# A hybrid decoder layer on eight cores: the last value tile through the inputs instead of its projection

### What does this kernel compute?

```python
def reference(x, w_in, conv_w, w_out, ln_gain, ln_bias):
    h_res = x
    for layer in range(DEPTH):
        proj = jnp.einsum('bsd,de->bse', h_res, w_in[layer])
        b_c, c_c, h_c, z_c, q, k, v, z_a = jnp.split(proj, 8, axis=-1)
        conv_out = jax.nn.silu(z_c) * _short_conv(b_c, c_c, h_c, conv_w[layer])
        attn_out = jax.nn.silu(z_a) * _stick_breaking_attention(q, k, v)
        mix = jnp.concatenate([conv_out, attn_out], axis=-1)
        sub = jnp.einsum('bse,ed->bsd', mix, w_out[layer])
        h_res = _layer_norm(DEEPNORM_ALPHA * h_res + sub, ln_gain[layer], ln_bias[layer])
    return h_res
# attention, per head, strictly causal:
#   z = q.k / sqrt(d)
#   w[t,s] = sigmoid(z[t,s]) * prod over s<j<t of (1 - sigmoid(z[t,j]))
#   o[t] = sum over s of w[t,s] * v[s]
```

### What does the change do?

The values of tile 3 are not projected any more (four units `v`, two of each head group). The x of the tile, which lies with the features on the partitions, is turned over by eight DMA transposes, so that the tokens lie on the partitions. Eight new units `y`, one for each 128 features, multiply it with the attention weights of steps 0 to 3, for all 8 heads and the 64 late tokens. The result is split into high and low parts, and `late_output` multiplies the value weights with it, in steps 5 and 7, into the same accumulator as the values of the later steps. The weights of steps 0 to 3 are kept in the value tile's room; the values matmuls of steps 0 to 3 are gone. The four values units ahead of step 0 are now those of tile 2, three key units of tile 2 stand there as well, and the loads, the places of the absorbed queries and the number of fill pieces in the first 16 halves are set anew.

```diff
--- before.py
+++ after.py
@@ -107,21 +107,25 @@
...
-UNITS_PRE = [("v", 0, 3, 0), ("v", 1, 3, 0), ("v", 0, 3, 1), ("v", 1, 3, 1), ("v", 0, 2, 0), ("q", 0), ("q", 1), ("k", 0, 2),
-             ("k", 1, 2)]
-FILL = [('k', 2, 2),
-          ('k', 3, 2),
+UNITS_PRE = [("v", 0, 2, 0), ("v", 1, 2, 0), ("v", 0, 2, 1), ("v", 1, 2, 1), ("k", 0, 2), ("q", 0), ("q", 1), ("k", 1, 2),
+             ("k", 2, 2)]
+FILL = [('k', 3, 2),
           ('bz', 0),
           ('bz', 1),
-          ('v', 1, 2, 0),
           ('k', 0, 1),
+          ('y', 0),
+          ('y', 1),
+          ('y', 2),
+          ('y', 3),
           ('bz', 2),
           ('k', 1, 1),
-          ('v', 0, 2, 1),
-          ('v', 1, 2, 1),
+          ('y', 4),
+          ('y', 5),
+          ('y', 6),
+          ('y', 7),
+          ('bz', 3),
           ('za', 0),
-          ('bz', 3),
           ('v', 0, 1, 1),
@@ -152,7 +156,7 @@
...
-HALF_PIECES = [3, 9, 2, 2, 5, 7, 1, 8, 3, 11, 4, 6, 9, 8, 12, 10, 4, 11, 4, 6, 6, 5, 4, 16, 7, 10, 3, 16, 6, 7, 6, 10, 0, 10, 2, 9, 2, 5, 7, 10, 2, 7, 2, 6, 1, 11, 0, 1]
+HALF_PIECES = [3, 9, 2, 0, 5, 6, 1, 6, 8, 26, 4, 6, 20, 19, 12, 5, 4, 11, 4, 6, 6, 5, 4, 16, 7, 10, 3, 16, 6, 7, 6, 10, 0, 10, 2, 9, 2, 5, 7, 10, 2, 7, 2, 6, 1, 11, 0, 1]
 LATER = {('bz', 3): 3, ('v', 1, 2, 1): -2, ('v', 1, 2, 0): 1, ('v', 0, 1, 1): 2, ('v', 0, 2, 1): 1, ('bz', 1): 2, ('h', 3): -1, ('k', 0, 0): 2, ('bz', 0): 1, ('za', 0): 2, ('k', 2, 2): 3, ('v', 0, 1, 0): -1, ('k', 3, 1): 1, ('k', 1, 1): -1, ('h', 2): -1, ('c', 1): -1, ('h', 1): 1, ('o', 0): 2, ('c', 3): -1, ('c', 2): 1, ('o', 1): -2, ('k', 1, 2): 1, ('bz', 2): -1, ('v', 0, 0, 0): -1}
@@ -194,7 +198,7 @@
...
-HI_UNITS = [u for u in range(NU) if UNITS[u][0] in "qkv"]
+HI_UNITS = [u for u in range(NU) if UNITS[u][0] in "qkvy"]
@@ -214,9 +218,10 @@
...
 LAST_CHUNKS = list(range(CHUNKS + HP, 2 * CHUNKS))
-TOP = NKT - 1
+TOP = NKT - 2
+ABSORBED_TILE = NKT - 1
 SIDE_BY_SIDE = 4
-FIRST_BLOCKS = range(NTB - SUB, NTB)
+FIRST_BLOCKS = range(TOP * SUB, (TOP + 1) * SUB)
 PARTS = [slice(0, 2), slice(2, 4), slice(4, DCH)]
@@ -250,6 +255,8 @@
...
                         for i, part in enumerate(PARTS)]
+    if kind == "y":
+        return [(0, [])]
     if kind == "za":
@@ -285,27 +292,29 @@
...
 SPLITS = {
-    -45: [('x', 15, 0), ('w', 6, 0, 0), ('w', 6, 1, 0), ('x', 14, 0), ('w', 6, 2, 0), ('w', 6, 3, 0), ('x', 13, 0), ('x', 12, 0), ('x', 15, 1), ('w', 6, 0, 1), ('w', 6, 1, 1), ('x', 14, 1), ('w', 6, 2, 1), ('w', 6, 3, 1), ('x', 13, 1), ('x', 12, 1), ('x', 15, 2), ('w', 6, 0, 2), ('w', 6, 1, 2), ('x', 14, 2), ('w', 6, 2, 2), ('w', 6, 3, 2), ('x', 13, 2)],
-    -40: [('x', 12, 2), ('x', 11, None)],
-    -35: [('x', 10, None), ('own', 0)],
-    -30: [('own', 1), ('own', 2), ('own', 3)],
+    -45: [('x', 11, 0), ('w', 6, 0, 0), ('w', 6, 1, 0), ('x', 10, 0), ('w', 6, 2, 0), ('w', 6, 3, 0), ('x', 9, 0), ('x', 8, 0), ('x', 11, 1), ('w', 6, 0, 1), ('w', 6, 1, 1), ('x', 10, 1), ('w', 6, 2, 1), ('w', 6, 3, 1), ('x', 9, 1), ('x', 8, 1), ('x', 11, 2), ('w', 6, 0, 2), ('w', 6, 1, 2), ('x', 10, 2), ('w', 6, 2, 2), ('w', 6, 3, 2), ('x', 9, 2)],
+    -40: [('x', 8, 2), ('w', 5, 0, None)],
+    -35: [('own', 0), ('own', 1)],
+    -30: [('own', 2), ('own', 3)],
     -25: [('w', 4, 0, None), ('w', 4, 1, None)],
-    -20: [('w', 4, 2, None), ('w', 4, 3, None), ('w', 5, 0, None), ('w', 5, 1, None)],
-    -15: [('w', 5, 2, None), ('w', 5, 3, None), ('x', 9, None), ('x', 8, None)],
+    -20: [('w', 4, 2, None), ('w', 4, 3, None), ('w', 5, 1, None)],
+    -15: [('w', 5, 2, None), ('w', 5, 3, None), ('x', 15, None)],
+    -10: [('x', 14, None), ('x', 13, None)],
+    -5: [('x', 12, None)],
     0: [('w', 3, 0, None)],
     1: [('w', 0, 0, None)],
-    2: [('x', 7, None)],
-    4: [('x', 6, None)],
+    4: [('x', 7, None)],
+    5: [('x', 6, None)],
     6: [('x', 5, None)],
...
     17: [('w', 3, 2, None)],
-    25: [('w', 7, 0, None)],
-    28: [('w', 7, 1, None)],
-    31: [('w', 3, 3, None)],
-    34: [('w', 0, 3, None)],
+    25: [('w', 3, 3, None)],
+    28: [('w', 0, 3, None)],
+    31: [('w', 7, 0, None)],
+    34: [('w', 7, 1, None)],
     35: [('x', 2, None)],
...
@@ -420,8 +429,9 @@
...
 WARM_UP = 10
-KQ_PLACES = [(NPRE - 2, 3), (NPRE - 2, 4), (NPRE - 1, 3), (NPRE - 1, 4)]
-N_FIRST = LOAD["w", G_K, 0, None]
+LATE_OUTPUT_STEPS = (5, 7)
+KQ_PLACES = [(NPRE - 2, 3), (NPRE - 1, 0), (NPRE - 1, 2), (NPRE - 1, 3)]
+N_FIRST = LOAD["w", G_Q, 2, None]
 ROW_LOADS = NL
@@ -470,6 +480,10 @@
...
         kq_lo = parts[:, :, :, BANK:WIDE]
+        absorbed_hi, absorbed_lo = (v_all[:, ABSORBED_TILE, i, :, :].rearrange("p s c -> p (s c)")
+                                    .rearrange("p (n h t) -> p n h t", n=ABSORBED, t=LATE) for i in range(2))
+        xn_hi = k_all[:, 0, :, :, :].rearrange("p i a t -> p (i a t)").rearrange("p (c s d) -> p c s d", s=SUB, c=DCH)
+        xn_lo = v_all[:, 0, :, :, :].rearrange("p i s c -> p (i s c)").rearrange("p (c s d) -> p c s d", s=SUB, c=DCH)
         KT_SLOTS = [KV_SLOTS + pair for pair in range(PAIRS)]
...
@@ -536,6 +552,10 @@
...
+        def values_until(n):
+            return n - ABSORBED + 1
         def bank_of(u):
@@ -596,6 +616,19 @@
...
+        def weight_places(n):
+            if n < ABSORBED:
+                return tuple(t[:, n, :, STEPS[n][2]:LATE] for t in (absorbed_hi, absorbed_lo))
+            return tuple(seen(t[:, n % 2, :], n) for t in (wt_hi, wt_lo))
+        def y_place(c, part):
+            c %= DCH // 2
+            if c < 2:
+                return k_all[:, 1, part, HP + c, :].rearrange("p (r t) -> p r t", r=2)
+            return v_all[:, 1, part, 2 * (c - 2):2 * (c - 2) + 2, HW:2 * HW]
         def output_of(dims, n):
@@ -631,6 +664,8 @@
...
                 return k_hi[:, unit[2], unit[1], :], k_lo[:, unit[2], unit[1], :]
+            if kind == "y":
+                return y_place(unit[1], 0), y_place(unit[1], 1)
             _, g, t, half = unit
@@ -678,7 +713,15 @@
...
                         .then_inc(keys_turned[pair], 16)
-            for i in range(N_EARLY_LOADS, NL):
+            for i in range(N_EARLY_LOADS, N_EARLY_LOADS + RAW):
+                load(sync, i)
+            sync.wait_ge(split_done, N_EARLY_LOADS)
+            for c in range(0, DCH, 2):
+                for place, t in ((xn_hi, xt_hi), (xn_lo, xt_lo)):
+                    sync.dma_start_transpose(place[:, c:c + 2, :, :].rearrange("p c s d -> p (c s) d"),
+                                             t[:, ABSORBED_TILE % X_TILES, c:c + 2, :].rearrange("p c t -> p (c t)"))\
+                        .then_inc(x_turned, 16)
+            for i in range(N_EARLY_LOADS + RAW, NL):
                 load(sync, i)
@@ -739,6 +782,14 @@
...
                 prods = []
+                if kind == "y":
+                    c = unit[1]
+                    for n in reversed(range(ABSORBED)):
+                        s = STEPS[n][1] % SUB
+                        hi, lo = weight_places(n)
+                        for m, (a, b) in enumerate(((xn_hi, hi), (xn_hi, lo), (xn_lo, hi))):
+                            prods.append((n, a[:, c, s, :], b, n == ABSORBED - 1 and m == 0, n == 0 and m == 2))
+                    return prods
                 if kind == "k":
@@ -771,7 +822,15 @@
...
                     pe.wait_ge(proj_free[bank(u)], taken(former))
+                if unit == ("y", 0) and piece == 0:
+                    pe.wait_ge(wtl_done, ABSORBED)
+                    pe.wait_ge(x_turned, 16 * DCH)
                 for i, (cols, lhs, rhs, start, stop) in enumerate(prods[first:end], first):
+                    if unit[0] == "y":
+                        last = mm(bank_of(u)[:, :].rearrange("p (h t) -> p h t", t=LATE)[:, :, STEPS[cols][2]:LATE],
+                                  lhs, rhs, start=start, stop=stop, skip_group_check=True)
+                        continue
                     if unit == ("o", 0) and i % 3 == 0:
@@ -803,6 +862,7 @@
...
                 b = STEPS[n][1]
+                pe.wait_ge(split_done, splits_before(x_loads(b)))
                 if n < 2:
@@ -879,6 +939,21 @@
...
+            def late_output(part):
+                u = UNITS.index(("y", DCH // 2 * (part + 1) - 1))
+                pe.wait_ge(proj_free[bank(u)], taken(u))
+                for c in range(DCH // 2 * part, DCH // 2 * (part + 1)):
+                    y_hi, y_lo = (y_place(c, i) for i in range(2))
+                    for a, y in ((w_hi, y_hi), (w_lo, y_hi), (w_hi, y_lo)):
+                        for pair in range(PAIRS):
+                            for parity in range(2):
+                                last = mm(o_acc[head_rows(parity), pair * PART + PART - LATE:(pair + 1) * PART],
+                                          a[:, W_SLOT["w", G_V, pair], c, head_rows(parity)],
+                                          y[:, parity, pair * LATE:(pair + 1) * LATE],
+                                          start=False, stop=False, skip_group_check=True)
+                last.then_inc(late_output_done, 1)
```

(41 more changed lines are left out.)

### Where does the old version spend its time?

How to read it: one execution, slowest core, us unless ns; L and a number is a source line. 1 busy time by engine, 2 the same in 40 slices (tenths; PEclk the granted TensorE clock), 3 DMA queues, 4 the chain that set the end, 5 groups by cost and what they waited for, 6 DMA issues and landing times.

```text
span 316.7 us, 7704 instructions; the slowest of 8 cores (314.9 to 316.7 us)
## 1 busy us (share of the span) xinstructions
PE 304.7 (96%) x3350; PEld 213.2 (67%) x3350; DVE 216.7 (68%) x341; ACT 188.9 (60%) x259; POOL 49.9 (16%) x49
## 2 busy tenths in 40 slices
PE   7999979999999999999999999999999999999991
PEld 3878854564488775888875687575875587874440
DVE  3669883456579648455657876697869898877076
ACT  4668753254388555545645788966677667566221
POOL 2000000010011102202101120232221312422203
PEclk9999998999999999999999999999999999999997
DMA  5999999807344202115412434042124151000003
GB/s 148 286 320 323 331 185 174 253 2 207 126 113 156 68 2 71 66 66 135 135 70 82 150 104 132 2 135 66 68 68 138 64 135 67 2 2 0 2 0 134
DMA packets 20866, 36.32 MB, mean 115 GB/s; under 512 B 10080, under 2 KB 12128, under 8 KB 20832
## 3 DMA queue, kind: packets, MB, share of 16 engines
q1 hardware_dynamic: 20544, 35.57, 38.5%
q10 hardware_dynamic: 288, 0.26, 0.2%
HBM read 32.68 MB, written 1.05 MB: 106 GB/s over the span
## 4 chain that ended last, share of the span: by engine, by line
PE 81%; DMA 8%; DVE 5%; SPq 3%; ACT 1%; issue 1%; DVEq 0%
PE proj L778 58%; DMA v_all<-in_x_blocks_dram 5%; PE arg L866 4%; PE arg L816 4%; PE arg L840 4%; PE o_acc L897 4%; DMA k_all<-in_x_blocks_dram 3%; SPq L660 3%; PE sums L852 2%; PE arg L945 2%; DVE xt_lo L1153 1%; PE arg L798 1%; DVE stats L1359 1%; DVE raw L1355 1%; DVE raw L1369 1%; ACT xt_hi L974 1%
## 5 line engine op out<-in xcount | busy, mean ns | idle before, releaser
L1420 POOL TENSOR_TENSOR parts<-wt,parts 128x640 f16<-128x640 f32 (+11 forms) x24 | 39.6, 1650 | 226.5 <-ACT parts L1056 226.5
L778 PE MATMUL proj<-w_hi,xt_hi 128*128 128x256 f16 x224 | 61.2, 273 | 1.3 <-DVE w_lo L1153 1.3
L778 PE MATMUL proj<-w_lo,xt_hi 128*128 128x256 f16 x224 | 61.1, 273 | 0.0
L778 PE MATMUL proj<-w_hi,xt_lo 128*128 128x256 f16 x224 | 61.1, 273 | 0.0
L778 PE MATMUL proj<-xo_hi,w_hi 128*128 128x256 f16 (+1 forms) x192 | 53.3, 278 | 0.0
L778 PE MATMUL proj<-xo_lo,w_hi 128*128 128x256 f16 (+1 forms) x192 | 53.2, 277 | 0.0
L778 PE MATMUL proj<-xo_hi,w_lo 128*128 128x256 f16 (+1 forms) x192 | 53.2, 277 | 0.0
L1153 DVE SCALAR_TENSOR_TENSOR w_lo<-raw,w_hi 128x1024 f16<-128x1024 f32 (+2 forms) x33 | 35.9, 1092 | 9.5 <-ACT w_hi L974 9.1
L1228 DVE SCALAR_TENSOR_TENSOR sp<-sums,sp 1x160 f32<-1x160 f32 (+10 forms) x84 | 27.6, 328 | 17.1 <-PE sums L852 16.2
L778 PE MATMUL proj<-xt_hi,w_hi 128*128 128x512 f16 x96 | 37.0, 385 | 1.9 <-DVE xt_lo L1153 1.9
L1038 ACT ACTIVATE parts<-sp 128x640 f16<-128x640 f32 (+11 forms) x24 | 19.4, 807 | 31.8 <-DVE sp L1228 27.7
(11 more groups left out here) (139 smaller groups left out, 527.7 us busy)
## 6 DMA issues: line engine op xcount, KB each, us to landing
raw<-in_w_blocks_dram SPq DMA_DIRECT2D x22, 512.0 KB, 3.8
raw<-in_x_blocks_dram SPq DMA_DIRECT2D x8, 512.0 KB, 3.5
raw<-in_w_out_dram SPq DMA_DIRECT2D x8, 512.0 KB, 3.5
k_all<-in_w_blocks_dram SPq DMA_DIRECT2D x4, 512.0 KB, 14.1
k_all<-in_x_blocks_dram SPq DMA_DIRECT2D x2, 512.0 KB, 10.6
v_all<-in_w_blocks_dram SPq DMA_DIRECT2D x2, 512.0 KB, 14.3
v_all<-in_x_blocks_dram SPq DMA_DIRECT2D x2, 512.0 KB, 15.6
raw<-in_x_own_rows_dram SPq DMA_DIRECT2D x2, 512.0 KB, 3.2
```

Source lines behind the costliest of these rows:

```text
L778: last = mm(bank_of(u)[:, cols], lhs, rhs, start=start, stop=stop, skip_group_check=True)
L1420: nc.gpsimd.tensor_tensor(seen(wt_lo[:, n % 2, :], n), seen(wt[:, :], n), seen(wt_hi[:, n % 2, :], n), ALU.subtract).then_inc(wtl_done, 1)
```

### How long did it take before?

| | us |
|---|---|
| median of 3 runs | 320.51 (319.99 to 320.62) |
| the profiled execution's own time | 318.43 |
| its span, slowest core (core 1) | 316.7 |
| its cores | 314.9 to 316.7 |
| PE busy | 304.7 (96%) |
| DVE busy | 216.7 (68%) |
| ACT busy | 188.9 (60%) |
| POOL busy | 49.9 (16%) |

### Faster or slower?

The edit cost 2.3% of the run time.

The changed kernel is slower. Its executions took 327.3 to 328.8 us against 320.38 us of the kernel before (320.0 to 320.6); the ratio is 1.0234, with a 95% interval of 1.0208 to 1.0260, so about 7.5 us.

A forecast was written before the change was run, and what follows sets the result against it. TensorE, busy 90% or more over nearly all slices, was taken to bound the part changed; -6.2 us of work, -1.5 us at the start and +1.2 us of stalls gave -6.5 us, so 314.0 us, range 310.5 to 318.0.

The forecast's parts named there:

- The sum of TensorE's work: Over the changed units and value matmuls: 22.8 us taken away, 16.6 us added, so 6.2 us less.
- The terms of what was added: TensorE's added work: y units 13.4 us (96 matmuls per step's weights), late output 3.2 us (192 matmuls of 64 columns).
- The gain at the start: Before step 0: the 1.9 us stand for the late early x block is no longer needed; 1.5 us gained.
- these transposes' issue times: The eight key transposes ahead of the x ones: issues ran from 39.0 to 51.3 us, about 1.5 us each.
- 1.2 us of new stalls in steps 4 to 6: Allowance for short y units (1.7 us each) beside two evacuations and their latency over two PSUM banks.
- nearly all of it on the path, since the later steps stay full of fill work: Whole kernel: nearly all of the summed -6.5 us was to show in the time.
- The forecast priced the evacuations by their durations: Beside the y units: two evacuations of about 0.6 us and their latency, within the 1.2 us stall allowance.
- The named way to slower: Step 0: late x transposes block ScalarE and its softplus work, TensorE idles, clock drops, about 323 us; slower 0.09.
- the 68 us of the forecast: Time by which the eight x transposes should land, before ScalarE must split the block waiting for them in step 0.

### Why was the prediction wrong?

**What was forecast and what came.** 314.0 us (310.5 to 318.0) was forecast, faster with a chance of 0.87; it came out slower by 2.3% (1.0234, interval 1.0208 to 1.0260), about 328 us. The main cause: TensorE's work fell nearly as summed, but the new order of the fill makes TensorE stand for 9.6 us between step 0 and step 8, where it stood for 0.01 us before (one core of each; the stretch took 92.7 to 93.4 us on all eight cores, against 86.9). On the three slowest cores it also waits 2.9 to 3.5 us ahead of step 0 for the last transpose of the key weights. Behind both the granted clock is lower. With these waits out by moved splits, moved evacuations, a later bz(1), and the turned keys of the last pair of heads left out (it used those of the third pair), the same number of matmuls took 0.9855 (0.9757 to 0.9953) of the time before.

**The sum of TensorE's work was nearly right.** Four value units and four steps of value matmuls less, eight y units and the late output more, was put at 6.2 us less. (Four value units of 5.34 us are 21.4 us and not 21.2, so the sum is 6.4.) Up to step 8, TensorE was busy for 62.14 + 86.92 = 149.06 us before and 61.37 + 83.56 = 144.93 us after; take off the 1.7 us that the lower clock added there and it is 143.3, so 5.8 us less. The terms of what was added held as well: the chain shows 12 matmuls of a y unit in 1.63 us (1.7 us forecast) and 96 of the late output in 1.64 us (1.6 forecast).

**The gain at the start came on some cores only.** 1.5 us was forecast. On a core that didn't wait for the transposed keys step 0 began 1.7 us earlier (64.53 against 66.19 us). On the slowest core it began at 70.68 us. TensorE reaches the queries of the last pair of heads about 1 to 3.5 us earlier than before (54.4 to 55.8 us against 56.5 to 58.4). The eight key transposes, which SyncE issues one behind another (from 39.9 to 54.4 us on the slowest core), don't come earlier: the last one landed at 54.2 to 59.2 us, before at 53.9 to 57.7. Before, TensorE came so late that it waited for it 0.6 us at most. With the last two of them left out the time fell by 3.8 us (interval 1.1 to 6.6), and the other waits stayed as they were. The forecast named these transposes' issue times and did not ask when their reader would now come.

**The step that failed: 1.2 us of new stalls in steps 4 to 6, and the rest of the gain "nearly all of it on the path, since the later steps stay full of fill work".** In its place stood the 9.6 us and 1.7 us of lower clock. The forecast took a TensorE that had been busy all the time as a TensorE that is bound only by its own work. In the kernel before, each unit was reached later than its data were ready; taking work out ahead of a unit brings the unit forward, and the splits and evacuations that feed it sit at fixed places in the in-order programs of ScalarE and VectorE, behind the softplus work of a coming step, which itself waits for TensorE's scores. Two cases were measured:

- The unit bz(1) began six pieces earlier in step 2, while the splits of its weights stayed behind the exponential of step 3. TensorE stood for 4.1 us, and the clock was 0.85 in the 11.15 us of that step on one core, 1.7 us more. With the two splits moved ahead of the exponential, and nothing else, the time fell by 4.9 us (ratio 1.0081). The Trainium skill, "TensorE: Matmul & The Clock Gate", section "Architectural detail: the array is 16× 32×32, not 1× 128×128", says that ScalarE's and VectorE's queues are strictly first in, first out; the trace agrees, ScalarE stood for 3.7 us before that exponential with both splits behind it.
- The seventh y unit, bz(3) and the first value unit behind them waited 1.5, 1.3 and 1.8 us for one of two PSUM banks. A y unit takes 1.65 us where a unit took over 5 before, so two begin and end within one half step, and both evacuations come behind VectorE's carries, which wait for TensorE's sums: VectorE was idle for 2.35 us ahead of them with both evacuations behind. The forecast priced the evacuations by their durations (0.6 us each) and not by their places. With the evacuations of the fifth and the seventh y unit moved by one place and that of bz(3) by two, and nothing else, the time fell by 4.0 us (ratio 1.0108).

**The named way to slower was the wrong one.** It had the x transposes land 8 to 10 us later than the 68 us of the forecast and block ScalarE in step 0, at 323 us. A part of it came: the last one landed at 72.8 to 77.1 us, and ScalarE stood for it on four cores, 2.4 us at most. The core with the 2.4 us needed 92.8 us from step 0 to step 8, no more than the others, and none of the four is one of the three slowest. With all eight left out, and the y units fed with x that was not turned, the ratio was 1.0230 (1.0142 to 1.0319) against 1.0234, with the stands as long as before: they are not what made the kernel slower. With the other waits out, one of 1.6 us on the slowest core led back to them; it was 1.1 us on the others.

**How the pieces add up.** Alone, the moved splits gave 4.9 us, the transposes left out 3.8 and the moved evacuations 4.0, together 12.7 us; all of them in one kernel, with bz(1) begun later as well, gave 12.1 us. The 3.8 and the 12.1 us are good to about 3 us only, so that the gains add up is likely and not shown to the microsecond. Not tried was a complete kernel with the key transposes issued earlier, so it stays open how much of the 3.8 us an order of the work can give back; nor was a complete one with both the splits and the evacuations moved.

### What carries over to other kernels?

When TensorE is busy all the time, its work sets the time only as long as every operand comes early; a change that takes work out ahead of other work has to be followed to the next unit on each stretch: what feeds it, where that stands in the other engines' programs, and what those wait for. Short units behind few banks must be priced by the place of their evacuation, not by its length. And when a start gets shorter, look up every transfer that used to land with little to spare.

### What did the runs show of the hardware?

The last key transpose took 3.1 us from issue to landing on two cores and 6.1 us on core 1, in the same execution. In the kernel before it took 3.1 and 3.2 us on two cores and 5.0 to 6.2 us on the other six. On core 1 the DMA engines moved small packets at about 200 GB/s until 55.7 us. Then, from 56 to 59 us, they moved this:

```profile
DMA packets 67, 0.28 MB, mean 93 GB/s; under 512 B 2, under 2 KB 2, under 8 KB 66
```

Of the packets under 512 B, which were all of the traffic from 53 to 56 us, only two came after 56 us, and the wait ended at 59.2 us. In between the queue had begun on the load of 4 KB packets behind the transpose. The DMA engines were not idle, their share was 0.76, but they moved only 93 GB/s. The Trainium skill, "DMA: Bandwidth & Descriptors", section "Queues, rings and completion order", says that a DMA's semaphore increment lands only after every earlier write from that DMA engine; no run here shows which write was waited for. What made this stretch slow was not found; landings of 5.1 to 6.2 us also came on seven cores with the x transposes left out, so it isn't theirs.

Behind the stand of 4.1 us TensorE's granted clock on core 3 was 0.84 in the mean from 88 to 98 us, between its two levels of 1.2 and 2.4 GHz. The same stand did not cost every core the same: from 86 to 98 us the mean was 0.86 on six cores, 0.72 on core 5, and 1.00 on core 7, whose stand was 3.9 us. In the kernel with the earlier splits, where TensorE stood for 1.8 us in the same place, it was 1.00 on all eight.
